# Gathering expert tokens straight from the residual in steps of 8 columns, with the norm's factor applied per slot

**Profiler page.** One profiled execution on the slowest core, in us unless ns is written; L12 is line 12 of the kernel. 1 busy time (PEld: TensorE's weight loads), 2 busy tenths in 40 slices (PEclk: granted clock), 3 DMA queues, 4 the chain that ended last, 5 costly groups with the idle time before them and its releaser, 6 DMA issues.

```text
span 785.6 us, 12379 instructions
## 1 busy us (share of the span) xinstructions
PE 753.3 (96%) x5328; PEld 423.6 (54%) x5328; DVE 220.3 (28%) x529; ACT 200.6 (26%) x388; POOL 21.4 (3%) x30
## 2 busy tenths in 40 slices
PE   7999999989999999999799999999899999999996
PEld 6855865874444434443278466668644344434431
DVE  3157735032110101010330865531511010101003
ACT  4144357240110110011233342761401100100010
POOL 0001000000000000000000010000000000000010
PEclk9999999999999999999999999999999999999998
DMA  9937242966999999999896262257599999999994
GB/s 372 400 149 254 85 174 98 388 270 254 420 419 420 422 421 418 419 421 419 342 429 286 108 217 109 108 213 322 215 373 419 421 421 421 421 417 419 420 417 162
DMA packets 34555, 253.07 MB, mean 322 GB/s; under 512 B 3285, under 2 KB 3413, under 8 KB 8144
## 3 DMA queue, kind: packets, MB, share of 16 engines
q1 hardware_dynamic: 29824, 239.21, 74.3%
q0 software_dynamic: 4256, 12.04, 4.1%
q10 hardware_dynamic: 432, 1.19, 0.4%
HBM read 247.74 MB, written 12.58 MB: 331 GB/s over the span
## 4 chain that ended last, share of the span: by engine, by line
PE 77%; DMA 14%; DVE 4%; ACT 3%; issue 1%; SPq 0%; DVEq 0%
PE banks L943 21%; DMA ring<-in_w_exp_down_dram 12%; PE banks L972 12%; PE banks L580 12%; PE banks L572 9%; PE banks L710 7%; PE banks L895 7%; PE banks L630 2%; DMA ring<-in_mixer_weights_dram 1%; PE banks L989 1%; ACT att_buf L1168 1%; PE banks L731 1%; PE banks L953 1%; PE banks L690 1%; PE banks L652 1%
## 5 line engine op out<-in xcount | busy, mean ns | idle before, releaser
L972 PE MATMUL banks<-ring,work 128*64 128x512 f32 x512 | 116.5, 604 | 9.4 <-DMA ring<-in_w_exp_down_dram 8.5
L580 PE MATMUL banks<-ring,work 128*128 128x512 f32 (+2 forms) x320 | 114.2, 513 | 0.1
L943 PE MATMUL banks<-ring,work 128*64 128x512 f32 x512 | 111.6, 594 | 0.9 <-issue 0.9
L580 PEld LDWEIGHTS banks<-ring,work 128*128 128x128 f32 x320 | 60.0, 190 | 46.6 <-issue 42.1
L943 PE MATMUL banks<-att_buf,work 128*64 128x512 f32 x384 | 84.2, 594 | 0.0
L972 PEld LDWEIGHTS banks<-ring,work 128*64 128x64 f32 x512 | 35.1, 138 | 77.7 <-issue 62.2
L943 PEld LDWEIGHTS banks<-ring,work 128*64 128x64 f32 x512 | 36.3, 137 | 70.2 <-issue 69.5
L895 PEld LDWEIGHTS banks<-work,n_buf 128*128 128x128 f32 x512 | 60.7, 192 | 25.0 <-issue 22.7
L572 PE MATMUL banks<-work,ring 128*128 128x256 f32 x320 | 71.4, 380 | 2.1 <-DMA ring<-in_mixer_weights_dram 1.7
L895 PE MATMUL banks<-work,n_buf 128*128 128x128 f32 x512 | 68.9, 283 | 2.1 <-DVE work L1502 2.1
L1608 DVE TENSOR_TENSOR work<-work,banks 128x512 f32<-128x512 f32 x16 | 11.0, 687 | 199.0 <-PE banks L943 199.0
(11 more groups left out here) (219 smaller groups left out, 607.8 us busy)
## 6 DMA issues: line engine op xcount, KB each, us to landing
ring<-in_w_exp_down_dram SPq DMA_DIRECT2D x30, 2048.0 KB, 16.0
ring<-in_mixer_weights_dram SPq DMA_DIRECT2D x16, 2048.0 KB, 13.6
ring<-in_w_exp_up_dram SPq DMA_DIRECT2D x16, 2048.0 KB, 17.4
att_buf<-in_w_exp_gate_dram SPq DMA_DIRECT2D x16, 2048.0 KB, 18.0
ring<-in_w_exp_gate_dram SPq DMA_DIRECT2D x16, 2048.0 KB, 14.6
att_buf<-in_w_exp_up_dram SPq DMA_DIRECT2D x8, 2048.0 KB, 19.0
work<-in_w_exp_up_dram SPq DMA_DIRECT2D x8, 2048.0 KB, 22.1
y_rows<-in_consts_dram POOLq DMA_DIRECT2D x8, 512.0 KB, 6.1
```

The lines of the kernel that those rows point to most:

```text
L580: last = mm(banks[:, bank, i * n:(i + 1) * n], h_t[:, c, t * P:(t + 1) * P], w[:, c, f0:f0 + n], start=c == 0, stop=c == KC - 1)
L943: last = mm(banks[r0:r0 + SLOTS, bank, :], xg[:, row, r0:r0 + SLOTS], w[:, e, c, :], start=j % 2 == 0 and c == 0, stop=j % 2 == 1 and c == ...
L972: last = mm(banks[r0:r0 + SLOTS, 5 + nh, :], hid_t[:, row, r0:r0 + SLOTS], w[:, e, c, nh * 512:(nh + 1) * 512], start=row == 0, stop=row = ...
```

**Starting point.**

| what | value |
|---|---|
| time, median of 3 | 785.72 us (785.58 to 786.1) |
| the profiled execution's own time | 787.37 us |
| its span in the profile | 785.6 us |
| mean granted TensorE clock | 0.996 |
| TensorE matmul busy | 753.3 us (96%) |
| VectorE busy | 220.3 us (28%) |
| ScalarE busy | 200.6 us (26%) |
| HBM read | 247.74 MB |

**Reference program.**

```python
def rms_norm(x, g):
    xf = x.astype(jnp.float32)
    y = xf * lax.rsqrt(jnp.mean(xf * xf, axis=-1, keepdims=True) + NORM_EPS)
    return (y * g.astype(jnp.float32)).astype(x.dtype)

def hierarchical_moe(h, w_rg, w_re, w_g, w_u, w_d):
    ...
    for e in range(MOE_N_EXPERTS):
        he = jax.nn.silu(t @ w_g[e]) * (t @ w_u[e])
        y = y + comb[:, e:e + 1] * (he @ w_d[e])

for l in range(DEPTH):
    ...
    x = x + mix @ w_out[l]
    h2 = rms_norm(x, ffn_norm_g[l])
    x = x + hierarchical_moe(h2, w_router_group[l], w_router_expert[l],
                             w_exp_gate[l], w_exp_up[l], w_exp_down[l])
```

**Change tried.** The gather reads the residual `x_tok` itself, with a step of 8 columns between the elements of the stationary operand, and `xn` is no longer written for the experts. The norm's factor becomes a fifth column of the small table that the selection matrix brings to the slots; it is applied as ScalarE's scale in the Silu of the gate values, and by VectorE in the product with the up values. The small product `sum_rows` moves from behind the hidden values' transposes to between the gate and the up products.

```diff
-        tab = view(small, 112 + 3 * NT * NCOL, 2, NT * 4)
-        slot_w = view(small, 128 + 3 * NT * NCOL, 2)
+        tab = view(small, 112 + 3 * NT * NCOL, 2, NT * 5)
+        slot_w = view(small, 132 + 3 * NT * NCOL, 2)
+        slot_r = view(small, 134 + 3 * NT * NCOL, 1)
...
+                x_cols = x_tok.rearrange("p t (q c) -> p t c q", c=KC)
+
                 def gather(k, hf, chunks=range(4)):
                     for c in chunks:
                         for t in range(NT):
-                            last = mm(banks[:, hf, c * P:(c + 1) * P], xn[:, t, 4 * hf + c, :], sel[:, k, t, :],
+                            last = mm(banks[:, hf, c * P:(c + 1) * P], x_cols[:, t, 4 * hf + c, :], sel[:, k, t, :],
                                       start=t == 0, stop=t == NT - 1)
...
                     for t in range(NT):
-                        last = mm(banks[:, 2, 0:4], sel[:, k, t, :], tab[:, k, 4 * t:4 * t + 4], start=t == 0, stop=t == NT - 1)
+                        last = mm(banks[:, 2, 0:5], sel[:, k, t, :], tab[:, k, 5 * t:5 * t + 5], start=t == 0, stop=t == NT - 1)
                     m_ix.by(last)
...
                 pe.wait_ge(m_sel.sem, m_sel.at(base, 1))
-                pe.wait_ge(s_xe.sem, s_xe.at(l, 1))
                 gather(0, 0)
...
                             m_free.by(last)
+                        if kind == 0:
+                            pe.wait_ge(s_tab.sem, s_tab.at(l, 1))
+                            sum_rows(k)
...
                     m_ht.by(last)
-                    pe.wait_ge(s_tab.sem, s_tab.at(l, 1))
-                    sum_rows(k)
...
-                act.wait_ge(s_rinv.sem, s_rinv.at(l, 1))
-                for t in range(NT):
-                    last = fn(xn[:, t], x_tok[:, t].rearrange("p (q c) -> p c q", c=KC), ACT.Copy, scale=rstd[:, t:t + 1])
-                s_xe.by(last)
                 load_table(ACT.Exp)
...
                     act.wait_ge(m_free.sem, m_free.at(it, 2))
-                    m_silu.by(fn(silu_g, banks[:, 3, :].rearrange("s (p c) -> s c p", c=FC), ACT.Silu))
+                    act.wait_ge(m_rs.sem, m_rs.at(it, 1))
+                    m_silu.by(fn(silu_g, banks[:, 3, :].rearrange("s (p c) -> s c p", c=FC), ACT.Silu, scale=slot_r))
...
+                dve.wait_ge(s_rinv.sem, s_rinv.at(l, 1))
+                for k in range(2):
+                    v.tensor_copy(tab[:, k].rearrange("p (t i) -> p t i", t=NT)[:, :, 4:5], rstd.unsqueeze(2))
...
+                    dve.wait_ge(m_ix.sem, m_ix.at(it, 1))
+                    m_rs.by(v.tensor_copy(slot_r, banks[:, 2, 4:5]))
                     dve.wait_ge(m_silu.sem, m_silu.at(it, 1))
                     dve.wait_ge(m_free.sem, m_free.at(it, 4))
-                    m_h.by(v.tensor_tensor(hid, silu_g, banks[:, 4, :].rearrange("s (p c) -> s c p", c=FC), ALU.mult))
+                    m_h.by(v.scalar_tensor_tensor(hid, banks[:, 4, :].rearrange("s (p c) -> s c p", c=FC), slot_r, silu_g,
+                                                  ALU.mult, ALU.mult))
```

More of the change, by code:

```diff
@@ L295, in build @@
         tab_r = view(small, 112 + NT * NCOL, NT, 2 * NCOL)
-        tab = view(small, 112 + 3 * NT * NCOL, 2, NT * 4)
-        slot_w = view(small, 128 + 3 * NT * NCOL, 2)
-        assert 130 + 3 * NT * NCOL <= 544
+        tab = view(small, 112 + 3 * NT * NCOL, 2, NT * 5)
+        slot_w = view(small, 132 + 3 * NT * NCOL, 2)
+        slot_r = view(small, 134 + 3 * NT * NCOL, 1)
+        assert 135 + 3 * NT * NCOL <= 544
         rot_g = view(small, 544, 2, NT, 2 * ROT)
@@ L365, in build @@
         s_rinv = signal("router_rstd", 1)
-        s_xe = signal("expert_tokens_normed", 1)
         s_xt = signal("x_transposed", OUT_CHUNKS)
@@ L380, in build @@
         s_tab = signal("first_slot_table", 1)
+        m_rs = signal("slot_rstd_copied", 1)
         m_ix = signal("slot_rows_summed", 1)
@@ L1504, in pair_table @@
                 def pair_table(k, c):
-                    return v.tensor_copy(tab[:, k].rearrange("p (t i) -> p t i", t=NT), tab_r[:, :, bass.ds(2 * c, 4)])
+                    return v.tensor_copy(tab[:, k].rearrange("p (t i) -> p t i", t=NT)[:, :, 0:4], tab_r[:, :, bass.ds(2 * c, 4)])
                 def name_rows(k, value):
```

**Outcome.** Change in run time: +7.3%.

The changed kernel takes 844.17 us (median; 844.0 to 846.05) against 785.65 us for the kernel before beside it: a ratio of 1.0734, 95% interval 1.0701 to 1.0767. It is slower by 58.5 us. The forecast had the direction and the main cause, but 829 us was too low, and 844 lies above the range's upper end of 838.

The account below looks back on a forecast made before the run. TensorE and the weight stream were taken as almost equally long. Per layer 3.5 ahead of the loop plus 24.6 in it less 4.5 of waits gives 23.6 us; two layers 47, taken as 43: 829 us, range 785 to 838.

Parts of the forecast that it names:

- Ahead of the loop nothing is won: Ahead of the loop: removing ScalarE's normed copy gains nothing, as the first gather was held by VectorE's selection.
- TensorE time beyond the 4.5 us a layer in which TensorE waits for weights shows in the end: In the expert loop: added TensorE time hides only under about 4.5 us of weight waits a layer; the rest shows.
- The load's rate halves, plus 110 ns a load: Gather's stationary operand load with the 32-byte step: half the rate, 110 ns more each, 3.5 us a pair of 32 steps.
- The small product only moves, about zero: In the expert loop: moving the small product, with the factor riding on operations that run anyway, costs about zero.
- Part may overlap, so I take 43 us: Whole kernel, two layers: of the full price of 47 us part may overlap, so 43 us was taken.
- The rival, TensorE reading at full rate with this step: Gather's load: the step costs TensorE nothing and the time stays at 785.7 us; chance of within 0.2%: 0.24.

**Why the prediction had the right sign and too small a size.**

**The main cause.** The change makes TensorE read the gather's stationary operand in steps of 8 float32 columns, 32 bytes. Its load took 192 ns packed and 333 ns with the step, and the gather's matmuls, which overlap with the loads, follow each other every 250 ns (16 in 4.00 us) instead of every 124 ns (16 in 1.98 us). With that step alone put into the kernel before, in the same buffer as ever, the kernel took 840.11 us, 1.0667 times the kernel before beside it; with the changed kernel's gather put back onto a packed copy, and all else left as changed, it took 785.47 us, ratio 0.9979. So the step makes nearly all of the 58.5 us, and undoing it alone gives them back.

**"Ahead of the loop nothing is won": right.** The loop runs over 8 pairs of experts in each of two layers. Removing ScalarE's copy ahead of it was worth nothing. The copy ended at 173.26 us, and the first gather, started at 175.69 us, waited for VectorE's selection. In the changed kernel it starts at 175.74 us and waits for the same line.

**"TensorE time beyond the 4.5 us a layer in which TensorE waits for weights shows in the end": right.** In layer 0 the last products (those that add the last pair to the tokens) begin at 389.41 us before and at 418.69 us after, 29.3 us later. The terms: the first gate product starts 184.21 - 180.47 = 3.7 us later, then 7 pairs at 30.04 - 25.74 = 4.3 us each give 30.1 us, and the last pair, which has no gather behind it, adds about 0.3 us for the small product. Together 34.1 us, less the 4.5 us that TensorE waited for weights before and no longer does: 29.6 us. (In the second layer these waits were 4.0 us before.) The DMA engines' share between 250 and 350 us fell from 1.01 to 0.84; each pair's TensorE work, 30.04 us where it was 25.74, now keeps the stream waiting instead.

**"The load's rate halves, plus 110 ns a load": the step that missed, a size too small.** The prediction took 0.86 ns a column from the difference of a 64 and a 128 column load, doubled it, and got plus 3.5 us a pair. Measured, the spacing of the gather's matmuls grew by 250 - 124 = 126 ns, to 1.95 ns a column with the long step, and with the step alone in the kernel a pair took 4.05 us more. In 7 pairs of two layers the missing 0.55 us make 7.7 us. The halving came out, 250 against 124 ns; what was too small is the 0.86 ns that it was applied to. A load's record is no measure of its rate, because the records overlap: 16 packed loads of 192 ns each fill only 1.86 us, as the kernel before shows (start us, us):

```profile
194.35 1.86 PEld L895 LDWEIGHTS banks<-work,n_buf 128*128 128x128 f32 x16 [0.81 <-issue]
```

The packed spacing, 124 ns for 128 columns or 0.97 ns each, doubled, would have given 32 x 124 ns = 4.0 us a pair. ScalarE's copy with the same step of 32 bytes, from which the halving was read, took 2.09 ns for one element; taken as it stands it gives 268 ns for a load of 128, on the other side of the 250 measured. The two readings bracket the truth, and a range should have reached to both: 268 - 124 = 144 ns more a load is 4.6 us a pair.

**"The small product only moves, about zero": missed, small.** In its new place, between the gate and the up products, and with a fifth column, it took 0.54 us instead of 0.34, and the products around it 14.04 instead of 13.88 us, while the quarter of the gather behind it shrank by 0.10 (2.00 us with the step alone, 1.90 in the changed kernel). The net is 0.25 us a pair, 4 us in the 16 pairs. It costs that only because TensorE bounds the changed kernel all through: with the packed operand the same 0.25 us vanished under the waits for weights, and the time was 785.47 us.

**"Part may overlap, so I take 43 us" instead of 47: missed.** Almost nothing did: the load grew by 141 ns and the spacing of the gather's matmuls by 126 ns, and every one of them stands in the chain. The three corrections add up: 829 + 4 for the overlap + 7.7 for the load + 4 for the small product is about 845 us, and 844.17 was measured. The load's size is the largest of them; alone it would have left the time at 837 us, inside the range.

**The rival, TensorE reading at full rate with this step,** is refuted for 16 and 32 bytes, where the load took 328 and 333 ns. It holds nearly for a step of 2 columns, 8 bytes: 196 ns, and 788.46 us against 787.06 beside it (ratio 1.0015, interval 0.9999 to 1.0031).

**What to carry to other kernels.**

Here a layout copy on an engine with time to spare was free, and a strided stationary operand on the engine that bounds the kernel was not. Before dropping such a copy, look at what the wait ahead of its reader ended on (here VectorE's selection, so that the reader started 2.4 us after the copy) and price the strided load. If a step is needed, keep two float32 elements within 16 bytes: here a step of 2 cost 4 ns a load, a step of 4 cost 136. Read a rate from how often loads follow each other, and not from the length of one record. When TensorE and the weight stream are almost level, write down the slack per layer (here 4.5 us) first; added work beyond it counts in full, and so does every small reordering on TensorE.

**What the runs showed of the hardware.**

The price of a step is a jump, not a slope. Loads of 128 float32 columns took 192 ns packed, 196 ns in steps of 8 bytes, 328 ns at 16 bytes and 333 ns at 32.

ScalarE shows a like jump in its copies of 128x1024 float32 from the tokens, which the runs happened to write in several orders. It is the read that has gaps, the write is contiguous. Medians are the middle of the three numbers. In whole rows (the kernel with the step of 8 alone), in runs of 4 elements (step of 4), in runs of 2 (step of 2), and one element every 32 bytes (the kernel before):

```profile
L1217 ACT ACTIVATE n_buf<-x_buf,small x4: 1132/1140/1148, 172.2 to 586.4; 128x1024 f32<-128x1024 f32 x4
```
```profile
L1218 ACT ACTIVATE n_buf<-x_buf,small x4: 1132/1141/1149, 169.2 to 581.9; 128x1024 f32<-128x1024 f32 x4
```
```profile
L1218 ACT ACTIVATE n_buf<-x_buf,small x4: 1205/1216/1227, 169.5 to 560.5; 128x1024 f32<-128x1024 f32 x4
```

The first two took 1140 and 1141 ns, the third 1216, the fourth 2144.

For VectorE no run has the same copy with and without the gaps. Its normed copy at the head of a layer reads the same tokens in the same steps of 32 bytes, and took 1152 ns in the kernel before. The other three rows are its operations of that kind on contiguous float32: 512 elements and 256 elements, and 256 elements with a factor for each partition, which the normed copy has too:

```profile
L1307 DVE TENSOR_SCALAR n_buf<-x_buf,small x4: 1149/1152/1156, 7.0 to 395.9; 128x1024 f32<-128x1024 f32 x4
L1326 DVE TENSOR_SCALAR att_buf<-att_buf x2: 426/426/427, 23.3 to 409.3; 128x512 f32<-128x512 f32 x2
L1333 DVE TENSOR_SCALAR work<-work x2: 293/294/294, 47.6 to 433.6; 128x256 f32<-128x256 f32 x2
L1328 DVE TENSOR_SCALAR att_buf<-att_buf,small x4: 345/345/346, 23.6 to 409.9; 128x256 f32<-128x256 f32 x4
```

256 more elements cost 132 ns, and the factor 51 ns. From these I estimate 426 + 2 x 132 + 51 = 741 ns for 1024 contiguous elements, so the 1152 ns suggest that VectorE pays for the gaps too, about 410 ns or 0.4 ns an element, where ScalarE pays (2144 - 1140) / 1024 = 0.98. This is an estimate; the packed copy was not run.

The Trainium skill, page "SBUF — State Buffer", section "Door 1: The DMA port swizzle", tells of 16-byte lines, of which an access needs at least two hits each to run at full bandwidth. The traces of TensorE and ScalarE agree with that rule: two elements a line cost little (196 ns against 192, 1216 against 1140), one a line costs much (328 and 2144 ns). The same passage gives 4 float32 as how far one can stride for free; here a step of 4 in TensorE's load took 328 ns instead of 192, and the measurement decides.
